# Norm tables shared, running sums rearranged, two first MLP units interleaved, and 14 unread bf16 products added

## The diff under test

- Eight hand-placed loads (some in loops) of one ScalarE table set that holds both Ln and Exp, after the Silu, Gelu, Sin and Square passages.
- For groups 0 and 5 (before the first MLP and at the very end) the last block's squares are not added by GpSimd: TensorE multiplies `accx` by ones and then the last `sqr` by ones into the same bank. The sum of group 0 stands in bank 5. GpSimd does one add less in both, which the helper `adds` counts.
- Behind the sum of group 0, TensorE does 14 bf16 products of 128x128x512 into bank 4; nothing reads them.
- The first two units of the first MLP stage are interleaved (`first_two`): six products for each block of activations, three for each of two banks.
- The copy of the rotary keys into 8 heads (`kh`) goes from GpSimd to ScalarE, ahead of `split(uk)`.
- VectorE forms the low parts `blo` 6 and 7 after `maxima(0)` and `maxima(1)`, and TensorE waits for `mix_t` and not for `mix_lo` ahead of scores 2 and transpose 0.
- The last scaling of the output is done by VectorE alone (8 blocks), where GpSimd had 3 of them.

```diff
--- before.py
+++ after.py
@@ -92,6 +92,8 @@
         cnt[64 * (g % 2):64 * (g % 2) + 64, g // 2] = 1.0 / n
     return cf, cb, fr, cnt
 
+
+LN_EXP = "natural_log_exp_and_others"
 
 VEC = [("b_mod", 48), ("norm1", 8), ("norm2", 8), ("final1", 8), ("ssdn", 8), ("gdnn", 1),
        ("convw", 34 * TAPS), ("convb", 34), ("mixn0", 8), ("mixn1", 8), ("qn0", 3), ("qn1", 3),
@@ -657,6 +659,16 @@
             if gr in (1, 3):
                 for i in (1, 2, 4):
                     ring["c", gr // 2, i] = len(ring)
+
+        direct = {0: ring["x", 0, KB - 1], 5: ring["x", 5, KB - 1]}
+
+        def adds(n):
+
+            return n - (n > direct[0])
+
+        def sum_bank(g):
+
+            return bank[5 if g == 0 else 7]
 
         def f_up(j, b):
             return 8 * j + b
@@ -889,10 +901,7 @@
                 tail_load(job, j)
 
             for b in range(KB):
-                if b < 5:
-                    sp_.wait_ge(fin_dve, fin_dve_0 + b + 2)
-                else:
-                    sp_.wait_ge(fin_pool, b - 4)
+                sp_.wait_ge(fin_dve, fin_dve_0 + b + 2)
                 sp_.dma_start(out[b * P:(b + 1) * P, :], blk(pf, b)).then_inc(out_stored, 16)
             sp_.wait_ge(out_stored, 16 * KB)
 
@@ -1388,8 +1397,14 @@
 
             def group_sum(g, acc, bk):
 
-                pe.wait_ge(sq_added, ring["y" if g == 1 else "x", g, KB - 1] + 1)
-                return pe.matmul(bk[:, :], const("ones"), acc[:, :], start=True, stop=True)
+                if g not in direct:
+                    pe.wait_ge(sq_added, adds(ring["y" if g == 1 else "x", g, KB - 1] + 1))
+                    return pe.matmul(bk[:, :], const("ones"), acc[:, :], start=True, stop=True)
+                n = direct[g]
+                pe.wait_ge(sq_added, adds(n))
+                pe.matmul(bk[:, :], const("ones"), acc[:, :], start=True, stop=False)
+                pe.wait_ge(xsq_ready, n + 1)
+                return pe.matmul(bk[:, :], const("ones"), sqr[n % 2][:, :], start=False, stop=True)
 
             def head_sum(h):
 
@@ -1423,12 +1438,31 @@
                 if k < 4:
                     head_sum(2 * k)
                     head_sum(2 * k + 1)
-            group_sum(0, accx, bank[7]).then_inc(gsum_full, 1)
+            group_sum(0, accx, sum_bank(0)).then_inc(gsum_full, 1)
+            for _ in range(14):
+                pe.matmul(bank[4][:, 0:4 * P], cbf(0), b4(cbf(1)), start=True, stop=True)
 
             blocks = range(KB)
+
+            def first_two(job, o):
+
+                for k in range(2):
+                    pe.wait_ge(lo_ready, job.u0 + k + 1)
+                    pe.wait_ge(taken, taken_0 + o + k - 1)
+                for s in blocks:
+                    pe.wait_ge(a_lo, a_lo_0 + s + 1)
+                    c = slice(s * P, (s + 1) * P)
+                    for k in range(2):
+                        x = (job.u0 + k) % 2
+                        mm = passes(bank[(o + k) % 2][:, :], whi[x][:, c], wlo[x][:, c], blk(ahi, s), blk(alo, s), s == 0, s == KB - 1)
+                        if s == KB - 1:
+                            mm.then_inc(unit_done, 1)
+
             for j, (up, down) in enumerate(mlp_jobs()):
-                for b in range(KB):
-                    unit(up.u0 + b, first_out[up.name] + b, ahi, alo, blocks, (lambda s: (a_lo, a_lo_0 + s + 1)) if j + b == 0 else None)
+                if j == 0:
+                    first_two(up, first_out[up.name])
+                for b in range(0 if j else 2, KB):
+                    unit(up.u0 + b, first_out[up.name] + b, ahi, alo, blocks)
                 for b in range(KB):
                     unit(down.u0 + b, first_out[down.name] + b, bhi, blo, blocks, (lambda s: (f_lo, f_lo_0 + f_up(j, s) + 1)) if b == 0 else None)
 
@@ -1442,7 +1476,7 @@
                             group_sum(g, accy, bank[6])
                         group_sum(g, accx, bank[7]).then_inc(gsum_full, 1)
                     elif i == 6:
-                        pe.wait_ge(sq_added, ring["c", l, 4] + 1)
+                        pe.wait_ge(sq_added, adds(ring["c", l, 4] + 1))
                         pe.wait_ge(grs_ready, g + 1)
                         pe.matmul(bank[7][:, :], const("ones"), accq[:, :], start=True, stop=True)
                         pe.matmul(bank[6][:, :], const("ones"), acckv[:, :], start=True, stop=True)
@@ -1526,7 +1560,7 @@
                     if m % 8 < 2:
                         pe.wait_ge(taken, taken_0 + first_out[f"uq{l}"] + h + 1)
                     if m == 2:
-                        pe.wait_ge(mix_lo, mix_lo_0 + 8 * l + 1)
+                        pe.wait_ge(mix_t, mix_t_0 + 2 * l + 1)
                     elif m > 2:
                         pe.wait_ge(e_ready, e_ready_0 + m0 + m - 2)
                     pe.matmul(bank[m % 3][:, :], qh[:, h * LAT + qb * P:h * LAT + (qb + 1) * P], blk(kh, h), start=True,
@@ -1566,7 +1600,7 @@
                         scores(m + 2)
                     pe.wait_ge(pn_ready, pn_ready_0 + m0 + m + 1)
                     if m == 0:
-                        pe.wait_ge(mix_lo, mix_lo_0 + 8 * l + 2)
+                        pe.wait_ge(mix_t, mix_t_0 + 2 * l + 2)
                         pe.wait_ge(uv_taken, l + 1)
                     elif m >= 2:
                         pe.wait_ge(pt_ready, pt_ready_0 + m0 + m - 1)
@@ -1606,6 +1640,7 @@
             for v in range(2):
                 act.activation(c_rows[:, v * D:(v + 1) * D], c_rows[:, v * D:(v + 1) * D], ACT.Silu).then_inc(c_ready, 1)
             need(const_loaded, 32)
+            act.preload_act_table_set(LN_EXP)
 
             need(x_loaded, 16)
             for b in range(KB):
@@ -1928,7 +1965,7 @@
                     return
                 n = ring[key]
                 if n >= 2:
-                    act.wait_ge(sq_added, n - 1)
+                    act.wait_ge(sq_added, adds(n - 1))
                 act.activation(sqr[n % 2][:, :], src, ACT.Square, scale=scale).then_inc(xsq_ready, 1)
 
             def gain(g, b):
@@ -1948,7 +1985,7 @@
             def group_rs(g):
 
                 act.wait_ge(gsum_full, gsum_full_0 + g + 1)
-                act.activation(lnb[:, :], bank[7][:, :], ACT.Ln, bias=EPS, scale=1.0 / D).then_inc(gln, 1)
+                act.activation(lnb[:, :], sum_bank(g)[:, :], ACT.Ln, bias=EPS, scale=1.0 / D).then_inc(gln, 1)
                 act.wait_ge(gln, g + 1)
                 act.activation(rsx[:, :], lnb[:, :], ACT.Exp, scale=-0.5).then_inc(ra_ready if g == 1 else grs_ready, 1)
 
@@ -2041,6 +2079,8 @@
                         act.activation(blk(pf, i), blk(pf, i), ACT.Gelu_apprx_tanh).then_inc(v_gelu, 1)
                         act.wait_ge(v_gelu, v_gelu_0 + 2 * l + b + 1)
                         act.activation(vsq[b][:, :], blk(pf, i), ACT.Square).then_inc(v_sq, 1)
+                        if b == 1:
+                            act.preload_act_table_set(LN_EXP)
                     elif i == 8:
                         act.wait_ge(qk_sum_full, qk_sum_full_0 + l + 1)
                         act.activation(lnb[:, :], bank[6][:, :], ACT.Ln, bias=EPS, scale=1.0 / KVR)
@@ -2060,10 +2100,16 @@
                     elif i >= 10:
                         act.wait_ge(taken, taken_0 + o + i + 1)
                         act.activation(blk(pf, i), blk(pf, i), ACT.Gelu_apprx_tanh).then_inc(u_gelu, 1)
+                        if i == 11:
+                            act.preload_act_table_set(LN_EXP)
                 for b in range(2):
                     act.wait_ge(vt_full, vt_full_0 + 2 * l + b + 1)
                     act.activation(vts[:, 4 * b * P:4 * (b + 1) * P], bank[4 + b][:, :], ACT.Identity).then_inc(vt_copied, 1)
 
+                act.wait_ge(kr_ready, kr_ready_0 + l + 1)
+                act.wait_ge(unit_done, JOB[f"uk{l}"].u0)
+                act.activation(kh[0:64, :].rearrange("p (h t) -> p h t", h=MH),
+                               tt[0][0:64, :].unsqueeze(1).broadcast_to((64, MH, LAT)), ACT.Identity).then_inc(kr_copied, 1)
                 split(JOB[f"uk{l}"].u0)
                 for b in range(2):
                     act.wait_ge(mix_t, mix_t_0 + 2 * l + b + 1)
@@ -2129,6 +2175,8 @@
                     for b in range(KB):
                         split(dn.u0 + b)
                         if j == 2:
+                            if b == 0:
+                                act.preload_act_table_set(LN_EXP)
                             stream_block(dn.name, b)
             group_rs(5)
 
@@ -2787,10 +2835,6 @@
                     dve.wait_ge(ws_full, ws_full_0 + 2 * l + b + 1)
                     after(dve.tensor_tensor(h4(rt[b][:, :]), h4(bank[2 + b][:, :]), b4(bsb[:, b * P:(b + 1) * P]), ALU.add))
                     dve.tensor_tensor(rt[b][:, :], rt[b][:, :], blk(pf, 10 + b), ALU.mult).then_inc(mix_t, 1)
-                split(JOB[f"uv{l}"].u0)
-                for b in range(2):
-                    dve.wait_ge(mix_hi, mix_hi_0 + 8 * l + b + 1)
```

(18 more changed lines are left out.)

## The computation

```python
def rmsnorm_2(x, g):
    xf = x.astype(jnp.float32)
    y = xf * lax.rsqrt(jnp.mean(xf * xf, axis=-1, keepdims=True) + EPS)
    return (y * g.astype(jnp.float32)).astype(x.dtype)

def sq_relu_mlp(h, w1, w2):
    return jnp.square(jax.nn.relu(h @ w1)) @ w2

# end of first_block (512 tokens, D_MODEL = 1024, D_FF = 4096)
x = x + g1 * (y_lat @ w_out[l])
x = x + g2 * sq_relu_mlp(modulate(rmsnorm(x, norm2_g[l]), sh2, sc2), w_mlp1[l], w_mlp2[l])
return rmsnorm(x, final_g)

# second_block, for l in range(2)
h = rmsnorm_2(x, mix_norm[l])
p = jnp.einsum('bsd,dn->bsn', h, w_in[l])
a = mla_mixer(...)     # rmsnorm_2 of h_q and h_kv, rope, softmax attention, 8 heads
b = pool_mixer(...)    # windowed means, then a small product
c = sg_mixer(...)      # gelu, rmsnorm_2 of v per head, a product along the sequence
x = x + jnp.einsum('bsn,nd->bsd', jnp.concatenate([a, b, c], axis=-1), w_o[l])
h = rmsnorm_2(x, ffn_norm[l])
x = x + jnp.einsum('bsf,fd->bsd', jax.nn.silu(h @ w_gate[l]) * (h @ w_up[l]), w_down[l])
return rmsnorm_2(x, final_norm)
```

## The kernel as it stood

| what | value |
|---|---|
| time of the profiled execution | 2413.18 us |
| span in the profile | 2411.4 us, 31110 instructions |
| PE busy | 2274.1 us (94%) |
| PEld busy | 1821.8 us (76%) |
| DVE busy | 1344.9 us (56%) |
| ACT busy | 976.4 us (40%) |
| POOL busy | 182.2 us (8%) |
| the chain that ended last | PE 84%, DVE 6%, ACT 5%, issue 2%, DMA 1% |
| mean granted TensorE clock | 0.98 of full speed |

### Its profile

The page is one execution under the profiler, slowest core; times in us unless marked ns, Lnnn a source line. Parts: engine busy times, 40 slices in busy tenths (PEclk is TensorE's granted clock), DMA queues, the critical chain, the costliest instruction groups (busy, mean ns, idle before and its releaser), DMA issues.

```text
span 2411.4 us, 31110 instructions
## 1 busy us (share of the span) xinstructions
PE 2274.1 (94%) x12442; PEld 1821.8 (76%) x12442; DVE 1344.9 (56%) x2090; ACT 976.4 (40%) x1593; POOL 182.2 (8%) x157
## 2 busy tenths in 40 slices
PE   3999999988998989999998999999999899999997
PEld 2798886755886768888876578888887558888885
DVE  8677777686775355443455644344454654434445
ACT  3555554444329342332444643222245454222222
POOL 0000000000100100000213020000011302000002
PEclk9999999998999989999999999999999999999998
DMA  6344426532544222222321022233232102322222
GB/s 261 105 131 132 175 79 199 172 100 70 163 147 160 96 81 96 97 97 95 101 91 53 27 65 94 98 99 99 97 104 79 53 18 81 103 96 96 96 94 81
DMA packets 117104, 252.27 MB, mean 105 GB/s; under 512 B 45088, under 2 KB 49952, under 8 KB 116192
## 3 DMA queue, kind: packets, MB, share of 16 engines
q1 hardware_dynamic: 102672, 215.14, 27.3%
q0 software_dynamic: 5136, 18.88, 2.4%
q10 hardware_dynamic: 9152, 16.26, 2.0%
HBM read 225.07 MB, written 25.17 MB: 104 GB/s over the span
## 4 chain that ended last, share of the span: by engine, by line
PE 84%; DVE 6%; ACT 5%; issue 2%; DMA 1%; SPq 1%; POOL 0%; ACTq 0%; DVEq 0%
PE bank L1371 19%; PE bank L1372 19%; PE bank L1373 19%; PE bank L987 8%; PE bank L986 3%; PE bank L1532 2%; PE bank L1252 2%; PE bank L1545 1%; DMA modw<-in_w_mod 1%; PE bank L1082 1%; PE bank L1084 1%; PE bank L1083 1%; PE bank L1289 1%; DVE wlo L2559 1%; PE bank L1574 1%
## 5 line engine op out<-in xcount | busy, mean ns | idle before, releaser
L1872 ACT ACTIVATE whi<-raw 128x1024 fp32r<-128x1024 f32 (+1 forms) x268 | 278.6, 1041 | 902.5 <-PE bank L1373 898.0
L1371 PE MATMUL bank<-ahi,whi 128*128 128x512 f32 x1152 | 454.4, 394 | 9.0 <-DVE alo L2673 6.0
L1372 PE MATMUL bank<-alo,whi 128*128 128x512 f32 x1152 | 450.7, 391 | 0.0
L1373 PE MATMUL bank<-ahi,wlo 128*128 128x512 f32 x1152 | 450.5, 391 | 0.0
L2559 DVE TENSOR_TENSOR wlo<-raw,whi 128x1024 fp32r<-128x1024 f32 (+1 forms) x268 | 328.4, 1226 | 131.6 <-ACT whi L1872 131.2
L1371 PE MATMUL bank<-bhi,whi 128*128 128x512 f32 x736 | 286.5, 389 | 0.0
L1372 PE MATMUL bank<-blo,whi 128*128 128x512 f32 x736 | 286.3, 389 | 0.0
L1373 PE MATMUL bank<-bhi,wlo 128*128 128x512 f32 x736 | 286.3, 389 | 0.0
L1371 PEld LDWEIGHTS bank<-ahi,whi 128*128 128x128 f32 x1152 | 217.6, 189 | 60.3 <-issue 11.4
L1372 PEld LDWEIGHTS bank<-alo,whi 128*128 128x128 f32 x1152 | 217.6, 189 | 46.0 <-issue 1.4
L1373 PEld LDWEIGHTS bank<-ahi,wlo 128*128 128x128 f32 x1152 | 217.6, 189 | 45.6
(11 more groups left out here) (437 smaller groups left out, 3658.2 us busy)
## 6 DMA issues: line engine op xcount, KB each, us to landing
raw<-in_s_gu SPq DMA_DIRECT2D x88, 512.0 KB, 3.3
raw<-in_s_qkvx SPq DMA_DIRECT2D x34, 512.0 KB, 3.9
late_modw<-in_w_mod POOLq DMA_DIRECT2D x32, 512.0 KB, 3.9
raw<-in_s_up SPq DMA_DIRECT2D x32, 512.0 KB, 3.3
raw<-in_s_down SPq DMA_DIRECT2D x32, 512.0 KB, 3.2
raw<-in_s_dn SPq DMA_DIRECT2D x32, 512.0 KB, 3.3
raw<-in_s_win SPq DMA_DIRECT2D x24, 512.0 KB, 3.3
raw<-in_s_zg SPq DMA_DIRECT2D x16, 512.0 KB, 3.5
```

The lines of the kernel that those rows point to most:

```text
L1371: pe.matmul(out, w_hi, x_hi, start=start, stop=False)
L1372: pe.matmul(out, w_hi, x_lo, start=False, stop=False)
L1373: return pe.matmul(out, w_lo, x_hi, start=False, stop=stop)
L1872: act.activation(whi[u % 2][:, 0:width[u + 2] * P], raw[u % 2][:, 0:width[u + 2] * P], ACT.Identity).then_inc(hi_ready, 1)
```

## On the chip

Change in run time: -1.3%.

The changed kernel takes 2377.18 us (median of 4 runs, 2374.73 to 2380.64) against 2408.53 us before (4 runs, 2404.82 to 2409.74; the first three alone have the median 2407.49). The ratio is 0.9873, with a 95% interval from 0.9856 to 0.9891: 31.35 us, or 1.3%, faster. It lies inside the forecast range of 2364 to 2390 us, 3 us above the forecast of 2374. The profiled execution took 2374.73 us, its span is 2372.9 us, and the mean granted clock is 0.986.

The account below looks back on a forecast made before the run. The prediction took TensorE (94% busy) to bound the kernel, so only its waits could be won. Its terms, 7.5 + 10 + 3 + 4 + 5 + 3.3 = 33 us, gave 2374 us, range 2364 to 2390 us.

Parts of the forecast that it names:

- gate heads: Gate heads: Ln/Exp pairs of eight heads lose two loads each, and TensorE's waits of 7.7 us go: -7.5 us.
- norms of q, k, v, both layers: Projections of both layers: the norm chain loses three or four loads, TensorE's two waits of 4.0 us go: -10 us.
- norm of the first projection: First projection: the wait of TensorE at L2747 loses three table loads: -3 us.
- rotary copy, queries and start of the softmax: Rotary copy leaves GpSimd, so `wlo` falls from 3.64 us towards 1.23; with the query chain: -4 us.
- first MLP units: First MLP: earlier start, two units end near 860.5, not 869.2; third's weights come 3.5 us later: net -5 us.
- end of the kernel: Kernel end: one add and one load less (1.3 us each), VectorE scales eight blocks in about 5.6 us: -3.3 us.
- The way to a slower kernel: Ln and Exp keep own loads, the 14 unread products take 6 us at half clock: 2412 us; chance of slower 0.02.

## Review

### Why the forecast of the time held, and which of its terms did not

**What makes the kernel faster: mostly the shared tables.** With the loads of the joint Ln and Exp table, which the change places by hand at seven points, taken out of the changed kernel it takes 2398.66 us, 12.7 less than before; with nothing but them added to the kernel before it takes 2389.84 us, 21.5 less. The whole change brings 31.35 us (2408.53 to 2377.18). So about two thirds are table loads of 1.28 us that stood between a norm's Ln and its Exp (66 loads before, 31 after), in places where TensorE waited for the norm. The remaining 12.7 us come from the other parts: the rotary copy (some 6 us by the run that put it back on GpSimd) and, as estimated from the traces without the loads' share, about 5 us at the end of the kernel and 3 us in the sum before the first MLP. The interleaving and the later first softmax took some of it back. The end, the sum and the softmax were not tried alone.

The Trainium skill, page "ScalarE: Activation LUTs", section "Table sets: the hidden batching unit", states that `natural_log_exp_and_others` holds both functions; the traces agree, with Ln and Exp back to back at 837.59 and 838.22 us once the set is loaded by hand.

**The sum, term by term.** Forecast against what the traces of the two kernels show at matching instructions, in us; a term is the time by which its stage became shorter:

| term | forecast | measured |
|---|---|---|
| gate heads | 7.5 | 5.1 |
| norms of q, k, v, both layers | 10 | 12.7 |
| norm of the first projection | 3 | 2.7 |
| rotary copy, queries and start of the softmax | 4 | 6.1 |
| first MLP units | 5 | 2.5 |
| end of the kernel | 3.3 | 6.5 |
| sum | 33 | 35.6 |

Ahead of these the profiled executions differ by 2.9 us that vary from run to run, and the measured terms add up to 4 us more than the 31.35 us between the medians, as executions of one kernel differ by 5 to 6 us. That the total came within 3 us of the forecast is in part luck: the errors of the terms, up to 3.2 us each, went in both directions and cancelled.

**Gate heads: the wait was taken as gone, and 2.3 us of it stayed.** The forecast took all 7.7 us of TensorE's waits there as won. TensorE still waits for the first pair of squares, 2.31 us where it was 0.87: they come after the Silus, and the hand-placed load now stands between the two. After that wait its products run slow, with a mean clock of 0.73 from 740 to 745 us, where before it was 1.00 through four waits of up to 2.8 us. The slow products are no sure part of the change: in the kernel with the rotary copy back, the same here, the clock stayed at 1.00 through the same wait and the stage took 98.8 us and not 100.5. So the stage gave 6.8 us without the fall of the clock and 5.1 with it, and not 7.5. In the four other kernels with this wait the stage took 100.4 to 100.5 us, so there the clock fell as well.

**Norms of q, k and v: right in mechanism, sized too small.** The forecast was that three or four loads less in each layer would end TensorE's wait for the normed queries and keys, worth 10 us with the slow products behind it. The two waits of 4.0 us went, and with them the stretch at the low clock behind each (0.71 from 1280 to 1290 us before, 1.00 after). That gave 6.8 and 5.9 us.

**Rotary copy: underestimated, and in part hidden by a new wait.** The forecast had VectorE's subtraction for the next weights, `wlo`, fall from 3.64 towards 1.23 us once GpSimd no longer copied the rotary keys beside it. It fell to 1.72, with GpSimd's pooling now running beside it, and TensorE still waits 1.7 us a layer instead of 3.6. With the stretch at the low clock behind that wait gone, this gave 3.4 and 3.5 us; with the copy put back on GpSimd `wlo` takes 3.64 us again and the kernel 2387.2 us. But the first softmax now comes late: VectorE does two subtractions (1.28 us) between its maxima and its first reciprocal. In the first layer TensorE waits 2.49 us there, its clock averages 0.66 in the next 5 us, and the stage gives back 1.3 us net of what the earlier queries brought. The wait is not a matter of the tables or of the copy: with the tables' loads taken out and with the copy put back TensorE still waits 11.7 us in all for softmax blocks (12.0 in the changed kernel), and with the tables alone on the kernel before it is 7.9 (8.6 before). That leaves the two moved subtractions, which is read from the trace and was not tried alone.

**First MLP units: the step that failed.** The forecast was that an earlier start and interleaving two units at full clock would end them 8.7 us earlier, less 3.5 for the third unit's weights, its clock fall included in a net of 5. It was 2.5. The earlier start is real: from the last `whi` to the first normed block it was 8.2 us and is 4.1 (one load, one add, sums at full clock). The two units did end about 8.3 us earlier than before (near 853 us with a lead of 8.0, against 869.3), about half of it by the interleaving. Then more than that half is given back. The time from the first normed block to the third unit's result was 25.5 us before and is 27.1, and 27.2 in the kernel with the rotary copy back, the same here; without the interleaving it is 25.5 again, with or without the 14 unread products. So the gain of 2.5 us is about that of the sums and the load, 4.1, less 1.7 that the interleaving cost, by these traces; the whole times, 2373.86 us without it and 2377.18 with it, point the same way with intervals that overlap. The two units end together, the weights of the third come 2.86 us too late, and the clock then stays low until about 862 us. The forecast named that fall but gave it no price of its own: thirteen products at 0.43 us and not 0.23 are about 2.6 us.

**The 14 unread products: no gain is shown.** With them TensorE waits 0.75 us and not 3.77 before the first MLP product and starts it at full clock, as the forecast assumed. Without them it starts at the low clock, but in the next wait, 2.87 us for the weights, it kept its full clock, and the stretch took 26.1 us, 1.1 less. That is one execution, and that the clock stayed up there may be chance: in the kernel without the shared tables the clock was low behind both waits (0.71 from 854 to 858 us, 0.58 from 870 to 874). What they are worth where the clock falls at the third unit either way stays open. Without the interleaving it makes no difference: the low clock is hidden behind the activations, which arrive every 1.45 us. The whole kernel has a ratio of 0.9854 to the one before without them and 0.9873 with them, with intervals that overlap.

**End of the kernel: the last scaling was worth more.** The forecast was 3.3 us, and the trace shows 6.5. One add (1.3 us) and one load (1.3 us) went as forecast, and the sum's two passes ran at full clock, about 1 us more. The scaling by VectorE alone was put at 0.7 us and gave 3.0, from 10.92 to 7.95 us between VectorE's first block and the end: five blocks beside GpSimd took 6.29 us and eight alone take 4.91, and the stores go out in order of block, so the fifth, ready at 2406.8 us, had held up three that GpSimd had finished at 2405.6. These shares are read from the two traces; none was tried alone. The Trainium skill, page "SBUF — State Buffer", section "Who interferes with whom", states that a VectorE instruction with two inputs in SBUF contends with a GpSimd instruction that reads SBUF. The traces agree: a block takes 0.68 us alone and mostly 1.74 beside GpSimd.

**The way to a slower kernel** was that Ln and Exp would keep their own loads beside the new ones and that the 14 products would take 6 us at half clock. Neither came: loads fell by 35, and the products took 3.19 us.

### What to carry to other kernels

Count the table loads, and look for those between two functions that feed one another while the bounding engine waits: 35 loads removed, 45 us of ScalarE's time, were worth 21.5 us of the program's time here; the rest stood where TensorE did not wait. Before two units are interleaved to fill the gaps between arriving blocks, ask when the buffers of the third come free: with two weight buffers both units end at once and the preparation of the next weights is exposed. Work that only keeps TensorE's clock up can pay only if the next thing it does would be slowed and TensorE sets the pace there; here a single unit took as long at either clock, since its activations came every 1.45 us a block. And when a stage holds a wait of 2 to 3 us, look at more than one execution before its clock is called an effect of the change.

### What the runs showed of the hardware

- Equal waits of TensorE did not have equal effects on the clock, even in the same code. It fell in the changed kernel behind a wait of 2.86 us for the third unit's weights, and it stayed at full speed in one of 2.87 us in the kernel without the 14 unread products, some 9 us after a rise from the low level; in the kernel without the shared tables an equal wait came as long after a rise, and the clock fell. In the gate heads the wait of 2.3 us came with a mean of 0.73 in the changed kernel and of 1.00 in the kernel with the rotary copy back. Before the change a wait of 2.8 us there left it at 1.00.
- The shortest wait behind which it fell among those looked at was 2.1 us, between the 14 unread products and the first MLP product in the kernel without the shared tables.
- Fourteen bf16 products of 128x128x512 took 3.19 us, 0.23 us each: as long as one of the fp32r products (0.23 us from start to start at full clock).
- A copy of 64x4096 fp32 took GpSimd 3.60 us and ScalarE 3.62 us, but beside GpSimd's a VectorE subtraction of 1.2 us took 3.64 us, and beside ScalarE's the VectorE operations on `kh` took 0.68 to 0.69 us, as elsewhere.
